# A four-layer transformer kernel: first mixer rewoven, inputs laid out by channels, end by token tile

## The edit

Layer 0 becomes a loop over 19 steps, one per weight unit: ikiw, iq0 to iq3, u0, u1, vg0, vg1, q0, k0, v0, q1, k1, v1, and four output units. The index products of one iq unit follow after a later unit (steps 2 to 5), the top-8 rounds are spread over steps 6 to 10, the gate stands at step 11, and the heads run in four pairs that begin at steps 11, 12, 14 and 15. Index, gate and head products alternate between the two halves of the array. The relative bias is one tile, split in a high and a low part, where a float32 product of two tiles was taken. The host passes x, the memory, the spatial weights, the norm gains and the convolution taps already laid out by channels, so their transposes on TensorE go (x in token layout is still loaded, for its sums of squares and the residual). The final norm of the first block and the first norm of the second are joined: one gain product, one combined scale. At the end, each token tile is added, normed and stored by halves.

```diff
-        pe.wait_ge(ident_loaded, 16)
-        pe.wait_ge(x_loaded, 32)
-        turned(0, 0, x)
...
-        for t in range(TT):
-            n = T if t else P
-            for w in range(4):
                 for e in range(2):
-                    f, o = fill(("index", t, w, e), 2 * (w % 2) + e)
...
-        def dsa_bias(o, c, h, t, n):
-            pe.matmul(o[:, c], anti, (bias1 if t else bias0)[:, h, 0:n], start=False, stop=False)
-            return pe.matmul(o[:, c], ident_b[:, :], picked_b[:, c], start=False, stop=True)
-
-        attention("dsa", A_HEADS, 0, ab_q, ab_k, ab_v, ab_p, ab_pT, dsa_bias)
-        project_out(0, 6, 1)
+        def index(w):
+
+            emptied(("iq", 0, w))
+            for t in range(TT):
+                n = T if t else P
+                o = [fill(("index", w, t, e), 2 + 2 * t + e)[1] for e in range(2)]
+                for c in range(2):
+                    for e in range(2):
+                        r = slice(e * 64, (e + 1) * 64)
+                        last = pe.matmul(o[e][:, c * n:(c + 1) * n], ab_iq[r, 2 * w + c, t * P:(t + 1) * P],
+                                         ikT[r, 0:n], start=True, stop=True)
...
+                for e in range(2):
+                    r = slice(e * 64, (e + 1) * 64)
+                    pe.matmul(o[e][:, c], ab_q[r, p, t * P:(t + 1) * P], ab_k[r, p, 0:n], start=True, stop=False)
+                for e in range(2):
+                    for part in (bias_high, bias_low):
+                        pe.matmul(o[e][:, c], anti_r[:, :], part[:, 2 * p + e, T - n:T], start=False, stop=False)
...
+        for u in range(19):
+            s = u - AB_PAIRS
...
+            if u >= 15:
+                out_unit(0, u - 15, 1, accs, values)
+            elif u == 0:
+                pe.wait_ge(x_split, 2)
+                unit_tokens(FIRST["ab_ikiw"], "ikiw", bank4(), xn_high, xn_low, 80)
+                pe.wait_ge(ident_loaded, 16)
+                spread_rstd(0)
+            else:
+                name, j = AB_UNITS[u]
+                unit = unit_tokens if name in ("v", "vg") else unit_columns
+                unit(FIRST[name, 0, j], (name, 0, j), bank4(), xn_high, xn_low, between=values)
+            if u == 1:
+                pe.wait_ge(ik_ready, 1)
...
+            if 2 <= u <= 5:
+                index(u - 2)
+            if u == 11:
+                pe.wait_ge(vg_ready, 1)
+                pe.wait_ge(wsT_ready, 1)
...
+            for p in range(4):
+                if s == AB_BEGIN[p] + 1:
+                    dsa_turned(p)
+            for p in range(4):
+                if s == AB_BEGIN[p]:
+                    dsa_logits(p)
...
-            if l in MEMORY_NORM:
-                memory_norm(MEMORY_NORM[l], l - 1)
...
-        ffn(1, 3, None)
+        ffn(1, 3, 5)
...
-            if l == 2:
-                pe.wait_ge(x_done, 5)
-                for q in range(4):
-                    turned(5, q, x)
...
# VectorE
+        TOP = {6: (0, 1), 7: (1, 5), 8: (5, 9), 9: (9, 13), 10: (13, 16)}
...
+            if 3 <= u <= 6:
+                scores(u - 3)
...
+            if u in TOP:
+                top(*TOP[u])
...
+                dve.tensor_tensor(rstd[:, :], rstd[:, :], row_rstd[:, :], ALU.mult).then_inc(rstd_ready, 1)
...
# end: one token tile after the other, by halves
+                dve.tensor_tensor(x[:, t, c], x[:, t, c], o[:, :], ALU.add).then_inc(final_added, 1)
...
+                last = dve.scalar_tensor_tensor(xs[:, t, c], x[:, t, c], row_rstd[:, t:t + 1], row_gain[:, c],
+                                                ALU.mult, ALU.mult).then_inc(final_ready, 1)
```

More of the change, by code:

```diff
@@ L295, in ffn_segment @@
         STREAM.extend([(None, 256)] * (3 * GROUPS))
[L297 to L304, removed]
+    segment("ab_ikiw", [(A["ikiw"], 80)])
+    for name, j in AB_UNITS[1:]:
+        segment((name, 0, j), columns(ab, AB_COL[name] + 256 * j, AB_COL[name] + 256 * (j + 1)))
+    rows = A["ab_w_out"][0].rearrange("(f p) c -> p f c", p=P)
+    segment(("out", 0), [(rows[:, k:k + 2, :], 256) for k in OUT_TILES[0]])
     ffn_segment(0)
@@ L449, in finish @@
         def finish(name, banks, part, after, turn_bank):
-            for h in range(2):
-                for t in range(TT):
+            order = [(t, h) for h in range(2) for t in range(TT)]
+            if after is None:
+                order.sort()
+            for t, h in order:
                     part(0, t, h)
@@ L549, in ffn @@
                 finish_turned(("down", l), after, 0)
[L553 to L594, removed]
@@ L661, in out_unit @@
                         accs.append(fill((("out", l), t, h), banks[2 * t + h])[1])
-            if l == 1:
+            if l == 0 and m < 2:
+                pe.wait_ge(yl_ready, 1)
+            elif l == 0:
+                for p in (2 * m - 4, 2 * m - 3):
+                    emptied(("values", 0, p))
+            elif l == 1:
                 emptied(("oT", m))
@@ L687, in out_unit @@
             last.then_inc(out_used, 1)
[L688 to L699, removed]
-        pe.wait_ge(ident_loaded, 16)
-        pe.wait_ge(x_loaded, 32)
-        turned(0, 0, x)
[L705 to L711, removed]
+            USED[u] = (out_used, 3 * l + m + 1, 0)
+        ring_banks = [(0, 1, 6, 7)]
         def bank4():
@@ L715, in bank4 @@
             return ring_banks[0][ring[0]]
[L717 to L733, removed]
-            f, o = fill(("ws", n), 4 + n)
-            for j in range(4):
-                last = pe.transpose(o[:, j * P:(j + 1) * P], ws[:, 4 * n + j, :], ident)
-            last.then_inc(bank_full[4 + n], 1)
@@ L754, in _, with dsa_logits @@
+        def dsa_logits(p):
+            if p == 0:
+                pe.wait_ge(bias_split, 2)
+                pe.wait_ge(anti_ready, 1)
+                pe.wait_ge(picked, 1)
+            emptied(("q", 0, p // 2))
+            emptied(("k", 0, p // 2))
+            o = [fill(("logits", 0, p, e), LOGIT_BANK[p % 2] + e)[1] for e in range(2)]
+            for t in range(TT):
+                n = T if t else P
+                c = slice(P, 3 * P) if t else slice(0, P)
                 for e in range(2):
-                    f, o = fill(("index", t, w, e), 2 * (w % 2) + e)
@@ L756, in _ @@
                     r = slice(e * 64, (e + 1) * 64)
-                    for c in range(2):
-                        last = pe.matmul(o[:, c * n:(c + 1) * n], ab_iq[r, 2 * w + c, t * P:(t + 1) * P],
-                                         ikT[r, 0:n], start=True, stop=True)
-                    last.then_inc(bank_full[f.bank], 1)
-        for j in range(2):
-            unit_columns(FIRST["ab_u"] + j, ("ab_u", j), bank4(), xn_high, xn_low)
-        for name in ("ab_v", "ab_vg"):
-            for j in range(2):
-                unit_tokens(FIRST[name] + j, (name, j), bank4(), xn_high, xn_low)
@@ L768, in _ @@
-        pe.wait_ge(vg_ready, 1)
-        pe.wait_ge(wsT_ready, 1)
-        for m in range(2):
-            f, o = fill(("gate", m), 6 + m)
-            for g in range(4 * m, 4 * m + 4):
-                r = slice((g % 2) * 64, (g % 2) * 64 + 64)
-                for n in range(TT):
-                    c = (g // 2 % 2) * T + n * P
-                    last = pe.matmul(o[r, c:c + P], ab_vg[:, n, g * 64:(g + 1) * 64], wsT[:, g, :],
-                                     start=True, stop=True)
-            last.then_inc(bank_full[6 + m], 1)
@@ new lines, in dsa_turned, with dsa_values @@
+        def dsa_turned(p):
+            for e in range(2):
+                f, o = fill(("turned", 0, p, e), LOGIT_BANK[p % 2] + e)
+                pe.wait_ge(prob_ready, 2 * p + e + 1)
+                for b in (0, P, 2 * P):
+                    last = pe.transpose(o[:, b:b + P], ab_p[2 * (p % 2) + e][:, b:b + P], ident)
+                last.then_inc(bank_full[f.bank], 1)
+        def dsa_values(p):
+            emptied(("v", 0, p // 2))
+            for e in range(2):
+                emptied(("turned", 0, p, e))
+            f, o = fill(("values", 0, p), LOGIT_BANK[p % 2])
+            for s in range(2):
+                for e in range(2):
+                    r = slice(e * 64, e * 64 + 64)
+                    c = slice((2 * p + e) * 64, (2 * p + e) * 64 + 64)
+                    last = pe.matmul(o[r, s * P:T], ab_v[:, s, c], ab_pT[2 * (p % 2) + e][:, T * s:T * s + T - s * P],
+                                     start=s == 0, stop=s == 1)
+            last.then_inc(bank_full[f.bank], 1)
@@ L874, in _ @@
                 heads_turned(3)
-        ffn(1, 3, None)
+        ffn(1, 3, 5)
         ring_banks[0] = (0, 1, 6, 7)
         for l in (2, 3):
-            for q in range(4):
-                emptied(("norm", MEMORY_NORM[l - 1], q))
+            pe.wait_ge(mem_split, l - 1)
             unit_columns(FIRST["mem", l], ("mk", l), bank4(), y_high, y_low)
+            pe.wait_ge(mem_ready, l - 1)
+            f, o = fill(("mem_spread", l), 4)
+            for t in range(TT):
```

(155 more changed lines are left out.)

504 lines of the change are left out of this document (289 added, 215 removed).

## The program it belongs to

```python
h = rms_norm(x, mix_norm[0])
q, k, v, iq, ik, iw, u, vg = split_cols(h @ ab_w_in[0], AB_SPLITS)  # 512 512 512 1024 64 16 512 512
ik = rms_norm(ik, ab_idx_k_norm[0])
# index score of 16 small heads: relu(iq . ik) weighted by iw; the 64 best keys of each token are kept
y_a = dsa_attention(q, k, v, iq, ik, iw, rel_bias)      # 8 heads of 64, with a relative bias
y_b = gmlp_spatial_gate(gelu(u), gelu(vg), ab_gmlp_norm[0], ab_w_s[0], ab_b_s[0])
x = x + jnp.concatenate([y_a, y_b], -1) @ ab_w_out[0]
x = x + conv_ffn(rms_norm(x, ffn_norm[0]), ...)
...
x = rms_norm(x, final_norm)            # end of the first block, after layer 1
xn = rms_norm_2(x, norm_mix[0])        # start of the second block, layer 2
mkv = rms_norm_2(mem, norm_mem[i]) @ w_mem_kv[i]        # layers 2 and 3
...
return rms_norm_2(h, norm_final)
```

## The kernel as it stood

| | before |
|---|---|
| median of 3 runs | 1418.45 us (1417.06 to 1429.2) |
| profiled execution, own time | 1419.35 us |
| span of the profiled execution | 1417.5 us |
| granted TensorE clock, mean | 0.977 |
| TensorE busy | 1337.9 us (94%) |
| VectorE busy | 911.4 us (64%) |
| ScalarE busy | 697.6 us (49%) |
| DMA | 221.56 MB, mean 156 GB/s |

### One profiled run, no edit

The page is one execution under the profiler, slowest core; times in us unless marked ns, Lnnn a source line. Parts: engine busy times, 40 slices in busy tenths (PEclk is TensorE's granted clock), DMA queues, the critical chain, the costliest instruction groups (busy, mean ns, idle before and its releaser), DMA issues.

```text
span 1417.5 us, 23722 instructions
## 1 busy us (share of the span) xinstructions
PE 1337.9 (94%) x9657; PEld 1240.6 (88%) x9657; DVE 911.4 (64%) x1240; ACT 697.6 (49%) x921; POOL 22.2 (2%) x41
## 2 busy tenths in 40 slices
PE   6978899999989999899998999899999999999996
PEld 6978699999889998799998887899998987899995
DVE  4367547777857876777776654665556655655554
ACT  4335445445487665645445644643335554533332
POOL 3000000000000001000000000000000000000000
PEclk9889999999999999999999999999999999999998
DMA  9624035555533426455555344355554533455550
GB/s 290 190 91 156 24 122 188 193 181 178 172 121 126 148 90 201 140 179 178 178 186 172 120 133 135 119 179 185 194 183 149 178 120 120 164 179 189 194 179 30
DMA packets 172393, 221.56 MB, mean 156 GB/s; under 512 B 6240, under 2 KB 156096, under 8 KB 172192
## 3 DMA queue, kind: packets, MB, share of 16 engines
q1 hardware_dynamic: 169856, 215.39, 46.3%
q0 software_dynamic: 2128, 5.01, 1.2%
q10 hardware_dynamic: 336, 0.12, 0.0%
HBM read 219.44 MB, written 1.06 MB: 156 GB/s over the span
## 4 chain that ended last, share of the span: by engine, by line
PE 84%; DVE 7%; ACT 5%; issue 3%; DMA 0%; ACTq 0%; DVEq 0%
PE bank L368 25%; PE bank L369 25%; PE bank L370 25%; ACT whigh L1045 2%; DVE wlow L1451 2%; PE bank L811 2%; PE bank L606 1%; PE bank L646 1%; PE bank L442 1%; PE bank L632 1%; ACT xs L1068 1%; DVE score L1702 1%; DVE conv_b L1578 1%; PE bank L564 1%; PE bank L786 1%
## 5 line engine op out<-in xcount | busy, mean ns | idle before, releaser
L1451 DVE TENSOR_TENSOR wlow<-raw,whigh 128x2048 fp32r<-128x2048 f32 (+1 forms) x203 | 461.3, 2282 | 268.1 <-ACT whigh L1045 268.0
L1045 ACT ACTIVATE whigh<-raw 128x2048 fp32r<-128x2048 f32 (+1 forms) x203 | 384.4, 1904 | 371.2 <-PE bank L370 369.2
L368 PE MATMUL bank<-xn_high,whigh 128*128 128x256 f32 x1928 | 551.6, 286 | 6.8 <-issue 3.6
L369 PE MATMUL bank<-xn_low,whigh 128*128 128x256 f32 x1928 | 547.3, 284 | 0.0
L370 PE MATMUL bank<-xn_high,wlow 128*128 128x256 f32 x1928 | 547.1, 284 | 0.0
L368 PEld LDWEIGHTS bank<-xn_high,whigh 128*128 128x128 f32 x1928 | 371.4, 193 | 13.4 <-issue 7.8
L369 PEld LDWEIGHTS bank<-xn_low,whigh 128*128 128x128 f32 x1928 | 371.6, 193 | 1.4
L370 PEld LDWEIGHTS bank<-xn_high,wlow 128*128 128x128 f32 x1928 | 371.4, 193 | 0.0
L368 PE MATMUL bank<-whigh,g_high 128*128 128x512 f32 x352 | 139.3, 396 | 8.5 <-DVE y_low L1502 5.3
L369 PE MATMUL bank<-wlow,g_high 128*128 128x512 f32 x352 | 138.6, 394 | 0.0
L370 PE MATMUL bank<-whigh,g_low 128*128 128x512 f32 x352 | 138.4, 393 | 0.0
(11 more groups left out here) (255 smaller groups left out, 1395.2 us busy)
## 6 DMA issues: line engine op xcount, KB each, us to landing
raw<-in_ffn_w_up SPq DMA_DIRECT2D x44, 1024.0 KB, 5.2
raw<-in_w_gate_up SPq DMA_DIRECT2D x44, 1024.0 KB, 5.1
raw<-in_ffn_w_down SPq DMA_DIRECT2D x22, 1024.0 KB, 4.9
raw<-in_w_down SPq DMA_DIRECT2D x22, 1024.0 KB, 4.9
raw<-in_c_w_in SPq DMA_DIRECT2D x16, 1024.0 KB, 5.4
raw<-in_ab_w_in SPq DMA_DIRECT2D x14, 1024.0 KB, 5.3
raw<-in_w_in_fox SPq DMA_DIRECT2D x10, 1024.0 KB, 5.5
raw<-in_w_in_moba SPq DMA_DIRECT2D x10, 1024.0 KB, 5.2
```

The costliest lines, as they stand in the source:

```text
L368: pe.matmul(o, lh, rh, start=start, stop=False)
L369: pe.matmul(o, lh, rl, start=False, stop=False)
L1045: act.activation(whigh[s][:, 0:w], raw[s][:, 0:w], ACT.Copy).then_inc(w_high, 1)
L1451: dve.tensor_tensor(wlow[s][:, 0:w], raw[s][:, 0:w], whigh[s][:, 0:w].bitcast(F), ALU.subtract).then_inc(w_low, 1)
```

## Measured

Change in run time: -3.9%.

The changed kernel takes 1364.91 us (median of 4 runs, 1362.79 to 1366.97) against 1418.42 us: a ratio of 0.9607 with a 95% interval of 0.9558 to 0.9656, or 53.5 us less. The span of the profiled execution fell from 1417.5 to 1363.0 us, 54.5 us.

What follows compares the result with a forecast made beforehand. TensorE was taken to bound the kernel nearly everywhere. Savings of 42 us (first mixer with its start), 8 (memory), 2 (joined norms) and 4 (end) sum to 56 us, so 1362 us, range 1345 to 1384.

Steps and rivals of the forecast that it cites:

- Heads: First mixer: four pairs of heads woven between units take 21 us, at the last layer's 5.2 us a pair.
- Everything beside the dense units: First mixer: index products, top-8 rounds, gate, heads and waits, beside 101 us of units, shrink from 80 to 43 us.
- Five us of waits on VectorE: First mixer: TensorE waits 5 us for VectorE, nearly as loaded while scores and top-8 rounds sit between weight splits.
- The case for the slower side: First mixer: VectorE falls behind, 15 projection units wait 4 us each, 60 us, kernel 1422 us; slower by over 1%: 0.02.
- The start near 12 us: Kernel start: without the 16 transposes of x, the first unit starts near 12 us, not 16.6.
- Layers 1 to 3: After the first mixer: 32 memory transposes gone save 9 us, less 1 for two spreads; joined norms save perhaps 2.
- Four us at the end: Last adds, norm and store, 12 us: early first token tile and stores in quarters save 4 us.

Runs made afterwards that it cites:

- the older products: Changed kernel, order kept, with index, gate, logit and value products issued half by half of the array and the relative bias as one float32 product: 1370.04 us.
- the bare order: Changed kernel with heads in their own stage, q, k, v ahead of u and vg, norm of ik after the last iq unit, index products in one block: 1377.84 us.

## Afterwards

### Why the prediction came out, and what in it did not

The prediction was 1362 us in a range of 1345 to 1384; 1364.9 us was measured. The total held, but two steps of it did not, and they lay on opposite sides.

**The main cause.** Of the 54.5 us of the profiled spans, 35.9 fall before the last add of the first mixer, and the largest part of them that runs could show is the order of the work there: with projections standing behind the long vector chains and the index work spread, it is worth 15.2 us, and little of that is a gain of woven heads. Marked by the last add of the mixer, in one profiled execution of each kernel, the 35.9 us divide so:

- 4.2 us from the start: the first product comes at 12.4 us instead of 16.6.
- 15.2 us from the order. With the heads in a stage of their own the last add came at 163.9 us instead of 161.7, with q, k and v also put ahead of u and vg at 171.7, and with the norm of ik behind the iq units and the index work in blocks as well at 176.9: 2.2, 7.8 and 5.2 us. By medians the three are 12.9 us together.
- 5 to 8 us from cheaper logits. With only the older products put back into the changed kernel the last add came 7.8 us later and the kernel took 5.1 us more; the rows at full clock give 4.2 us for the logits and bias of a pair against 2.3. From the start of the gate to the last add the kernel before took 54.2 us and the one in the bare order with the new products 49.1, or 5.1 less.
- The rest, 8 to 11 us, lies ahead of the gate, where the kernel before took 126.8 us from its first projection and the one in the bare order 115.4. No run took it apart. The rows show index products that kept TensorE busy 12.7 us at a clock of 0.50 where they took 7.2, and waits of 6.5 us for ik against 1.8 and of 8.3 us for vg against 6.3.

When the older products were put into the bare order too, the last add came at 188.5 us, 11.6 later, and the median rose by 18.5 us, with runs from 1384 to 1400. This does not say what the kernel before lost to its products. From the start of the gate on this kernel took 62.6 us against its 54.2, as its clock stayed at 0.50 for 16 us of logits that ran at 0.96 and 1.00 in the kernel before, and ahead of the gate it took 13.3 us less. Why the clock came back in the one and not in the other stays open. This kernel still ran 21.2 us under the one before (interval of the ratio 0.978 to 0.989). The traces give 22.8 us to the start, to what follows the first mixer, and to the end (4.2 + 15.2 + 3.4). That the two are so near is in part luck: in its first mixer this kernel was 8.4 us slower than the one before from the gate on and 13.3 us faster ahead of it.

**Heads: woven between units they were priced at 5.2 us a pair, as in the last layer, and the weave was to fill the waits of a mixer whose heads and index work ran alone.** No run prices a woven pair by itself, but the reason was wrong. With the eight heads in a stage of their own, on as many banks as the kernel before gave them, the kernel took 1365.6 us, 0.7 over the changed one. The same stage on only two pairs of banks, with its products issued as these allow, took 1379.8 us: 9.7 us of waits for copies and banks, and a granted clock of 0.62 from 126 to 162 us. What lay bare in the kernel before was not the heads but two vector chains ahead of them, 6.5 us for ik and 8.3 us for vg. Putting q, k and v ahead of u and vg laid the second bare again: 9.0 us, of which 6.3 are the wait; from 120 to 126 us, with the gate in them, the clock read 0.52. The first chain was not brought back: with the norm of ik behind the iq units its wait was 1.8 us, and that step with its index block cost 3.2 us.

**Everything beside the dense units: the forecast had it shrink from 80 to 43 us.** It shrank to 48 (149.3 less 101). This is the term of the first mixer that was mis-sized, by 5 us: missing in it was the low pace at the start. The first unit has 80 columns, and its 48 products stood 0.213 us apart, 10.2 us in all; the pace of 0.117 us came only near 25.5 us. With products of up to 256 columns in the same unit it came near 17 us, the unit took 7.5 us, and the first add of the mixer came 5.5 us earlier. The kernel before had shown much the same in the same unit: its products began at 46.0 us some 0.11 us apart, at 48.4 us the granted clock fell to 0.50 with TensorE busy throughout, and they stood 0.213 us apart until 58.6 us, 50 products in the ten microseconds from 48 to 58 where the full pace gives 85. There TensorE had also waited 1.7 us just ahead of the unit, and no run parts the two; only at the start was the width tried by itself. At the start of the changed kernel the granted clock reads 1.00 all the time, so there the low level shows only in the spacing. The Trainium skill, on the page "TensorE: Matmul & The Clock Gate", section "Seeing it yourself", warns that recorded clock events on trn2 can be unreliable; this stretch agrees, with 1.00 recorded beside products 0.213 us apart, the spacing that went with 0.50 in the kernel before. So the forecast's mixer ended at 156 us, the real one at 161.7.

**Five us of waits on VectorE in the first mixer.** TensorE idled 4.8 us there, 3.4 for VectorE and 1.4 for ScalarE. VectorE was busy 5.4 to 5.8 of every 6 us from 66 to 96 us, and TensorE did not wait once in that stretch. The case for the slower side, 4 us of waiting at each of the 15 units, did not come near.

**The start near 12 us.** 12.4 us, behind the split of x on VectorE, which ends then.

**Layers 1 to 3: 9 us for 32 transposes of the memory less 1 for two spreads, and 2 for the joined norm.** From the last add of the first mixer to that of the last mixer 15.2 us were gained, not 10. The steps seen on the chain: 0.6 us by the second mixer's last add, 5.6 across the feed-forward with the first memory norm, 1.0 over the third mixer with the join, 6.8 across the one with the second, 1.2 in the last mixer. So each memory norm gave 5.6 to 6.8 us, not 4. The transposes were priced too high: their price, 1.13 us for four, was read where the clock was low, and the 16 of the second norm took 1.9 us (from 916.5 us on), the 32 together about 5.5. The waits and the clock around them were put at nothing. In the kernel before TensorE waited 3.4 us for the scaled memory and 2.2 us for its low part at the first norm, and 3.2 us for the low part at the second, and behind each the clock fell (0.70 from 592 to 596 us, 0.76 from 920 to 924). In the changed kernel TensorE waited 2.9 us at the first, for a weight split, and at the second TensorE neither waited nor slowed. This under-count of 5 us nearly cancels the over-count of 6 us in the first mixer, so the total was met in part by luck. The runs did not take the memory apart; this rests on the two traces.

**Four us at the end.** 3.4 us. TensorE finished 51.1 us earlier, the span 54.5. The first token tile is normed early, but VectorE works in order: the add of the second tile waited at 1356.4 us behind the norm of the first, which waited for a table load of ScalarE. Timeline of the changed kernel (start us, us, engine, line, what):

```profile
1353.21 1.28 ACT L1432 ACT_TABLE_LOAD   x1
...
1356.36 1.28 DVE L2020 TENSOR_TENSOR x<-x,bank 128x512 f32<-128x512 f32 x2
```

The Trainium skill, "ScalarE: Activation LUTs", section "What ACT_TABLE_LOAD costs", gives about 1283 ns for such a load; the trace agrees with 1.28 us.

### What to carry to other kernels

Ask of each wait which independent work could stand there: moving projections behind the long vector chain of vg gave what weaving the heads did not, since a compact stage with enough banks already kept TensorE going. Price a wait of TensorE together with the clock behind it, and read the price of an instruction at full clock: a row from a slow stretch made the transposes look nearly twice as dear. The clock behind a wait is no fixed price, though: behind the same gate it came back at once in the kernel before and stayed at 0.50 for 16 us more in the kernel with the bare order and the older products. When undoing a part, give the undone version the banks and the order of issue it used to have, or the run measures those.

### What the runs showed of the hardware

- The pace stayed low with narrow products: at the start, 80-column products stood 0.213 us apart for 10.2 us, while products of up to 256 columns in their place reached the full pace near 17 us instead of 25.5. The granted clock read 1.00 in both. In the kernel before the clock fell from 1.00 to 0.50 at 48.4 us, in the middle of the same unit, with TensorE busy since a wait of 1.7 us that ended at 45.5 us.
- A stretch can be full and slow: in the kernel with the norms of ik and vg uncovered and the older products, TensorE was busy 6.00 of 6 us from 132 to 138 and from 138 to 144 us with the clock at 0.50; with alternating halves and the split bias it read 0.94 and 1.00 there.
- Alternating the two halves of the array left the gate as it was (277 ns a product against 276, 2.0 us either way). The 64-row logits gained: at full clock the wide ones of one head took 0.63 us when issued head by head, and those of two heads 0.63 us when alternated.
- A wide float32 bias product of one head took 0.63 us at full clock; in two parts, high and low, those of two heads took 0.66 us.
